# Block 1's mixing units 1 to 3: high and low parts of the input as one moving operand of 512 columns

## The diff under test

For units 1 to 3 of block 1, `h_hi` and `h_lo` lie side by side in one tensor, and a matmul with the high weights streams both, 512 columns, into a whole bank; a second one with the low weights streams `h_hi` into the first half of it. A unit's two halves lie in two banks, 6 and 7 for odd units and 0 and 1 for unit 2. A unit has 32 matmuls instead of 48. ScalarE copies the second halves of the two banks to the destination of the eviction, and VectorE adds the first halves to it and then scales it in a second pass.

```diff
@@ -46,6 +46,7 @@
 TURN_AFTER = [{i + 1: n for i, n in items.items()} for items in ITEM_AFTER]
 ROTATE_AFTER = 10
 RECURRENCE_AFTER = [10, 13]
+JOINED = [(1, 2, 3), ()]
 UNITS_OUT = 4
 LAST_ORDER = (0, 2, 1, 3)
 ROWS = [[0, 1, 2, 3], [0, 2, 3, 1]]
@@ -100,8 +101,8 @@
         w_lo = [sb(f"w_lo{s}", [P, UNIT], F32R) for s in range(SLOTS)]
         x = sb("x", [P, 2, D])
         h = sb("h", [P, KC, T])
-        h_hi = sb("h_hi", [P, KC, T], F32R)
-        h_lo = sb("h_lo", [P, KC, T], F32R)
+        h_both = sb("h_both", [P, KC, 2, T], F32R)
+        h_hi, h_lo = h_both[:, :, 0, :], h_both[:, :, 1, :]
         scratch = sb("scratch", [P, 2, 512])
         gate_s, act = [scratch[:, i, :].rearrange("p (t n) -> p t n", t=2) for i in range(2)]
         act_t = scratch[:, 0, :]
@@ -216,6 +217,7 @@
         near_copied, far_copied = sem("near_copied"), sem("far_copied")
         gsilu, rg_done = sem("gsilu"), sem("rg_done")
         heads_done = sem("heads_done")
+        low_copied = sem("low_copied")
         z_less, z_exp = sem("z_less"), sem("z_exp")
         zero_set = sem("zero_set")
         forget_ready, sig_ready, gate_ready = sem("forget_ready"), sem("sig_ready"), sem("gate_ready")
@@ -261,6 +263,15 @@
         def pair_no(b, L, i, t):
 
             return (4 * L, 4 * LAYERS + 6 * L)[b] + 2 * sum(name[2:] == "B" for name in MIX[b][:i]) + t + 1
+
+        def joined_no(L, i):
+
+            return len(JOINED[0]) * L + JOINED[0].index(i) + 1
+
+        def joined_banks(i):
+
+            at = 6 if i % 2 else 0
+            return banks[:, at:at + 2, :]
 
         def mix_no(b, L, r):
 
@@ -468,6 +479,22 @@
                                         k == 0, k == KC - 1)
                     if c == 0 and between is not None:
                         between()
+                last.then_inc(used, 1)
+
+            def joined(o, hi, lo, w, k):
+
+                both = mm, (o[:, :], hi[:, w], h_both[:, k, :, :].rearrange("p a t -> p (a t)"))
+                low = mm, (o[:, 0:T], lo[:, w], h_hi[:, k, :])
+                for n, (f, args) in enumerate((both, low) if k == 0 else (low, both)):
+                    last = f(*args, start=k == 0 and n == 0, stop=k == KC - 1 and n == 1)
+                return last
+
+            def joined_unit(two, u):
+
+                hi, lo = ready(u)
+                for c in range(2):
+                    for k in range(KC):
+                        last = joined(two[c], hi, lo, slice(k * 256 + c * P, k * 256 + (c + 1) * P), k)
                 last.then_inc(used, 1)
 
             def wide(o, a_hi, a_lo, w, u, start, stop):
@@ -847,7 +874,7 @@
                     if name[2:] == "B":
                         pe.wait_ge(pair_evicted, pair_no(b, L, j, t))
                         return
-                    if not is_pair(name) and j % 2 == t:
+                    if not is_pair(name) and (j % 2 == 0 if j in JOINED[b] else j % 2 == t):
                         pe.wait_ge(evicted, plain_no(b, L, j))
                         return
 
@@ -910,6 +937,10 @@
                 for i in range(1, nunits):
                     if is_pair(MIX[b][i]):
                         pair_unit(b, L, i)
+                    elif i in JOINED[b]:
+                        if i == 3:
+                            pe.wait_ge(evicted, plain_no(b, L, 1))
+                        joined_unit(PX if i % 2 else PB, mix_use(b, L, i))
                     else:
                         wait_bank(b, L, i, i % 2)
                         column_unit(PB[i % 2], mix_use(b, L, i), (lambda: recurrence_turns(b, L)) if b == 1 and i == RECURRENCE_AFTER[b] + 1 else None)
@@ -1218,6 +1249,18 @@
                         hp, tile = i // 2, i % 2
                         fn(h[:, hp, tile * P:(tile + 1) * P], head_bank(b, i)[:, 0:P], ACT.Copy).then_inc(head_copied, 1)
 
+                def copy_low(i):
+
+                    act.wait_ge(used, mix_use(0, L, i) + 1)
+                    src = joined_banks(i)[:, :, T:2 * T]
+                    if MIX1[i] == "nq0":
+                        for c in range(2):
+                            rev = bass.AP(tensor=aq.tensor, offset=aq[:, c, :].offset + T - 1, ap=[aq.ap[0], [-1, 4], [-4, 64]])
+                            ins = fn(rev, src[:, c, :].rearrange("p (r c) -> p r c", c=64), ACT.Copy)
+                    else:
+                        ins = fn({"gk": qk1[:, 1, :, :], "nk0": ak[:, 0:2, :]}[MIX1[i]], src, ACT.Copy)
+                    ins.then_inc(low_copied, 1)
+
                 def split_mixed(r):
                     if b == 1 and r in (0, 3):
                         act.wait_ge(head_copied, item_no(b, L, (4, 8)[r // 3]))
@@ -1268,6 +1311,8 @@
                         copy_head(turned)
                         act.drain()
                         fn(na_sq, h[:, 0:4, :], ACT.Square).then_inc(nsq, 1)
+                    if i in JOINED[b]:
+                        copy_low(i)
                     if not late and not (b == 0 and item == 3):
                         split(mix_use(b, L, i + 3))
                     if b == 0 and i == 0:
@@ -1686,13 +1731,21 @@
                 kind, half = name[:2], int(name[2]) if len(name) > 2 else 0
                 dve.wait_ge(used, mix_use(b, L, i) + 1)
                 src = banks[:, 3:5, 0:T] if i == 0 else PB[i % 2][:, :].rearrange("p (c t) -> p c t", c=2)
+                if i in JOINED[b]:
+                    dve.wait_ge(low_copied, joined_no(L, i))
+                    src = joined_banks(i)[:, :, 0:T]
                 pair = slice(2 * half, 2 * half + 2)
                 if kind == "nq":
 
                     for c in range(2):
                         dst = aq[:, 2 * half + c, :]
                         rev = bass.AP(tensor=dst.tensor, offset=dst.offset + T - 1, ap=[dst.ap[0], [-1, 4], [-4, 64]])
-                        ins = stt(rev, src[:, c, :].rearrange("p (r c) -> p r c", c=64), 0.125, rs[:, :].rearrange("p (r c) -> p r c", c=64),
+                        turned = src[:, c, :].rearrange("p (r c) -> p r c", c=64)
+                        if i in JOINED[b]:
+                            tt(rev, turned, rev, ALU.add)
+                            dve.drain()
+                            turned = rev
+                        ins = stt(rev, turned, 0.125, rs[:, :].rearrange("p (r c) -> p r c", c=64),
                                   ALU.mult, ALU.mult)
                     ins.then_inc(evicted, 1)
                     return
@@ -1700,6 +1753,10 @@
                        "fq": aq[:, 0:2, :], "fk": ak[:, 0:2, :], "dq": aq[:, 2:4, :], "dk": ak[:, 2:4, :],
                        "gq": qk1[:, 0, :, :], "gk": qk1[:, 1, :, :],
                        "hq": qk2[:, 0, pair, :], "hf": qk2[:, 1, pair, :]}[kind]
+                if i in JOINED[b]:
+                    tt(dst, src, dst, ALU.add)
+                    dve.drain()
+                    src = dst
                 if kind in ("gq", "fq", "dq"):
                     stt(dst, src, 0.125, wide(rs[:, None, :], P, 2, T), ALU.mult, ALU.mult).then_inc(evicted, 1)
                 else:
```

## What the kernel has to compute

```python
h = rmsnorm(x, mix_norm)
proj = h @ w_in
na_q, na_k, na_v, g_q, g_k, g_v, g_r, gf_code, gb_code = jnp.split(proj, offsets, axis=-1)
na_o = neighbourhood_attention(split_heads(na_q, 8), split_heads(na_k, 8), split_heads(na_v, 8), na_rpb)
...
qg = split_heads(g_q, 4) * (64 ** -0.5)
kg = split_heads(g_k, 4)
o_fwd = gla_chunked(qg, kg, vg, log_gf, True)
o_bwd = flip(gla_chunked(flip(qg), flip(kg), flip(vg), flip(log_gb), False))
...
x = x + jnp.concatenate([na_o, gla_o], axis=-1) @ w_out
```

## Where the time went without the edit

| | |
|---|---|
| time, median of 3 runs | 1973.68 us (1973.66 to 1974.8) |
| profiled execution, its span | 1971.4 us |
| TensorE matmul busy | 1961.0 us (99%) |
| VectorE busy | 1368.6 us (69%) |
| ScalarE busy | 1047.4 us (53%) |
| from 201 to 241 us (first layer's units 1 to 6): TensorE, VectorE, ScalarE busy | 40.00, 37.50, 23.48 of 40 us |

### One profiled run, no edit

The page is one execution under the profiler, slowest core; times in us unless marked ns, Lnnn a source line. Parts: engine busy times, 40 slices in busy tenths (PEclk is TensorE's granted clock), DMA queues, the critical chain, the costliest instruction groups (busy, mean ns, idle before and its releaser), DMA issues.

```text
span 1971.4 us, 26626 instructions
## 1 busy us (share of the span) xinstructions
PE 1961.0 (99%) x10822; PEld 1651.5 (84%) x10822; DVE 1368.6 (69%) x1690; ACT 1047.4 (53%) x1326; POOL 40.6 (2%) x73
## 2 busy tenths in 40 slices
PE   9999999999999999999999999999999999999998
PEld 8888988888888888888888898888888889888887
DVE  6666986666666697666666679766666667976665
ACT  5545575445544657544644466654454446765444
POOL 0120003000000000000000000000000000000000
PEclk9999999999999999999999999999999999999999
DMA  8765446665666544666566644456656664435662
GB/s 304 252 227 191 167 150 222 226 224 192 219 225 229 185 158 168 214 224 224 182 229 226 228 161 153 140 200 224 224 187 235 226 226 157 173 131 195 225 226 80
DMA packets 146603, 395.69 MB, mean 201 GB/s; under 512 B 82112, under 2 KB 100800, under 8 KB 104112
## 3 DMA queue, kind: packets, MB, share of 16 engines
q1 hardware_dynamic: 144560, 389.85, 57.1%
q0 software_dynamic: 1488, 3.78, 0.6%
q10 hardware_dynamic: 432, 0.35, 0.1%
HBM read 371.92 MB, written 19.66 MB: 199 GB/s over the span
## 4 chain that ended last, share of the span: by engine, by line
PE 90%; DVE 5%; ACT 2%; DVEq 1%; issue 1%; SPq 1%; ACTq 0%; DMA 0%
PE bank L458 84%; DVE w_lo L1386 2%; PE bank L503 1%; PE bank L690 1%; PE bank L705 1%; PE bank L545 1%; DVE arena L1524 1%; SPq L370 1%; PE bank L792 0%; ACT w_hi L956 0%; PE bank L811 0%; PE bank L527 0%; PE bank L626 0%; PE bank L773 0%; PE bank L749 0%
## 5 line engine op out<-in xcount | busy, mean ns | idle before, releaser
L1386 DVE TENSOR_TENSOR w_lo<-raw,w_hi 128x2048 fp32r<-128x2048 f32 x330 | 756.1, 2292 | 384.2 <-ACT w_hi L956 383.7
L956 ACT ACTIVATE w_hi<-raw 128x2048 fp32r<-128x2048 f32 x330 | 629.5, 1909 | 247.0 <-PE bank L458 244.4
L458 PE MATMUL bank<-w_hi,h_hi 128*128 128x512 f32 x1552 | 608.5, 392 | 0.2 <-DVE w_lo L1386 0.2
L458 PE MATMUL bank<-w_hi,h_lo 128*128 128x512 f32 x1552 | 604.3, 389 | 0.0
L458 PE MATMUL bank<-w_lo,h_hi 128*128 128x512 f32 x1552 | 604.1, 389 | 0.0
L458 PEld LDWEIGHTS bank<-w_hi,h_hi 128*128 128x128 f32 x1552 | 291.3, 188 | 63.1 <-DVE w_lo L1386 0.7
L458 PEld LDWEIGHTS bank<-w_hi,h_lo 128*128 128x128 f32 x1552 | 291.3, 188 | 61.0
L458 PEld LDWEIGHTS bank<-w_lo,h_hi 128*128 128x128 f32 x1552 | 291.4, 188 | 59.2
L458 PE MATMUL bank<-w_hi,act_hi 128*128 128x512 f32 x832 | 326.8, 393 | 0.0
L458 PE MATMUL bank<-w_hi,act_lo 128*128 128x512 f32 x832 | 324.2, 390 | 0.0
L458 PE MATMUL bank<-w_lo,act_hi 128*128 128x512 f32 x832 | 323.8, 389 | 0.0
(11 more groups left out here) (238 smaller groups left out, 1370.3 us busy)
## 6 DMA issues: line engine op xcount, KB each, us to landing
raw<-stream SPq DMA_DIRECT2D x331, 1024.0 KB, 4.9
spill<-scratch SPq DMA_DIRECT2D x71, 256.0 KB, 3.6
scratch<-spill SPq DMA_DIRECT2D x71, 256.0 KB, 2.7
arena<-arena SPq DMA_DIRECT2D x32, 64.0 KB, 2.6
arena<-rpb POOLq DMA_DIRECT2D x16, 66.5 KB, 3.8
x<-xt SPq DMA_DIRECT2D x4, 256.0 KB, 5.8
raw<-stream SPq DMA_DIRECT2D x2, 512.0 KB, 6.0
arena<-final_gain POOLq DMA_DIRECT2D x2, 512.0 KB, 5.9
```

The lines of the kernel that those rows point to most:

```text
L458: last = mm(o, a, r, start=start and n == 0, stop=stop and n == len(pairs) - 1)
L956: fn(w_hi[u % SLOTS][:, :], raw[u % RAW][:, :], ACT.Copy).then_inc(hi_done, 1)
L1386: tt(w_lo[u % SLOTS][:, :], raw[u % RAW][:, :], w_hi[u % SLOTS][:, :].bitcast(F32), ALU.subtract).then_inc(lo_done, 1)
```

## Forecast, written ahead of the run

TensorE was taken to bound most of the span, VectorE the first slots of block 1's mixing. Losses of 1.9 to 2.8 us a layer, together 3.8 to 5.6, likeliest 4.9, gave 1978.6 us, range 1976.6 to 1980.6.

## On the chip

Change in run time: +0.27%.

The changed kernel takes 1979.39 us, the median of seven executions (1978.88 to 1979.98), against 1973.68 us before in the same comparison (seven executions too, 1973.31 to 1974.8): 1.0027 times the time before, with a 95% interval from 1.0018 to 1.0037. That is 5.7 us slower. The profiled execution has a span of 1977.5 us, 6.1 us more than the one before.

A forecast was written before the change was run, and what follows sets the result against it.

The forecast's parts named there:

- TensorE's saving is small and goes into waits: Units 1 to 3 of block 1: TensorE saves some 0.2 us a unit, 1 us in six, mostly before waits for VectorE.
- VectorE's added time: Evictions in block 1: about 0.76 us more for units 1 and 3, 1.25 for unit 2, together 2.8 us a layer.
- ScalarE's copies hide in its waits: Evictions of units 1 to 3: ScalarE's copies, about 0.7 us each, fit into its waits for VectorE.
- How TensorE is held up at the span steps: At span step 2 in each layer, the small slack leaves TensorE held up by about 1.9 us.
- How much of VectorE's delay arrives: Block 1's mixing: 1.9 to 2.8 us a layer; in the first layer nearly all 2.8 may arrive through slab transfers.
- The strongest way to the other side: Not slower: VectorE's passes overlap or TensorE's idle slots absorb delay, leaving about 2 us, 1975.7 us; within 0.2% had chance 0.27.

## Looking back

### Why the prediction was right

**The main cause.** VectorE's extra passes are the loss. With the addition alone taken out, and the 512-column matmuls, the banks and ScalarE's copies kept, the kernel took 1973.23 us, as much as the kernel before it (1973.34 us), and TensorE's waits of 1.81 and 0.70 us for VectorE at the second and third step of the recurrence (span steps 1 and 2) were gone. The change itself took 1979.39 us against 1973.68. With the old matmuls and only a second pass on VectorE, the kernel took 1980.5 us; part of that is a wait of 1.4 to 1.5 us a layer for a bank, which the change does not have, so that run supports the cause and does not measure it. At 99% busy TensorE looks like the limit, but from the gate sums (VectorE's running sums of the gate, just ahead of unit 1's eviction) to the slab moves (the transfers of the value slabs) VectorE shows no idle time in the kernel before, and the chain of waits runs through it.

**TensorE's saving is small and goes into waits: right.** About 0.2 us a unit had been expected. A chunk's two matmuls start 0.23 and 0.12 us apart instead of three at 0.12; from the start of the code gates' matmuls, just ahead of unit 1, to the end of unit 2 TensorE takes 12.49 instead of 12.84 us, which is 0.17 us a unit, so about 1 us for six. With the addition taken out, the first slab products came only 0.35 and 0.10 us earlier, as they then waited 0.69 and 0.37 us for their transfers instead of 0.34 and none, and the time was 0.1 us lower, which is within the noise. The Trainium skill, "TensorE: Matmul & The Clock Gate", section "Back-to-back issue gap", adds a fixed 2.5 ns to each isolated matmul's columns; by that formula alone the 16 matmuls saved would be worth an estimated 0.04 us a unit. The trace has 0.17 us, and the measurement decides.

**VectorE's added time, 2.8 us a layer: right in kind, too small.** Units 1 and 3 came out as expected, 0.76 us more each. Unit 2, which is written turned, with a reversed stride, had been put at 1.25 us more and cost 1.60 (2.56 against 0.96 us): before, two passes that overlap, 0.48 us each; after, four passes, with a drain between the two of each half, 0.71 to 0.73 us from start to start over a drain and 0.55 to 0.57 us elsewhere. Two short gaps add 0.19 us: one of 0.07 us in front of unit 1's addition, and 0.12 us in front of unit 2's, where ScalarE's copy ends at 217.36 us and VectorE starts at 217.46. Together 3.31 us, and this is how much later the slab moves start. With units 1 and 3 alone joined the chain is 1.6 us longer, and the kernel took 1976.29 us.

**ScalarE's copies hide in its waits: right but for those 0.12 us.** They took 0.58 us for units 1 and 3 and 1.14 us for unit 2, where about 0.7 each had been put. With the copies kept and the addition gone, the slab moves start only 0.2 us later than before.

**How TensorE is held up at the span steps (the steps of the recurrence behind the units): right in kind.** The prediction put 1.9 us a layer at step 2. Its own rows give 1.7: 2.8 us less the slack of 1.06 us between the end of VectorE's scaling and the step's matmuls. By the same sum the measured 3.31 us give 2.25, and step 2 came 2.29 us later in the first layer. Most of that delay arises one step earlier than was said: in the first layer the waits are 0.40 us at step 0, 1.81 at step 1 and 0.70 at step 2. In the second layer step 2 came 3.13 us later, because the granted clock fell behind the wait at step 1. With seven matmuls that nothing reads filling that wait, it was 2.32 us.

**How much of VectorE's delay arrives: the first layer right, the second too small.** It had been reckoned that the second layer would lose only the 1.9 us at step 2, and the first nearly all of VectorE's delay through the slab moves. The first slab product came 2.92 us later in the first layer and 3.31 in the second, against VectorE's 3.31 and 3.35. In the second layer the kernel before had no wait at that product, so nothing had been put there. The changed kernel has none either: TensorE arrives late by itself. But with the seven matmuls in front of step 1, and the clock at 1.00, that product still came 3.22 us later, after a wait of 0.67 us for its transfer. So the transfers alone would have held it up nearly as long. The sum of both layers is 6.2 us; the times say 5.7 us, where 4.9 had been forecast. So the direction, the range and the main mechanism were right, and the size was short mainly by the turned unit's 0.35 us a layer and by the second layer.

**The strongest way to the other side did not come.** It had VectorE's passes overlap, or idle slots of TensorE take the delay back, with 1975.7 us. The passes on either side of a drain lay 0.71 us and more apart, and TensorE's delay was kept: the one later wait in block 1's mixing, 0.69 us for ScalarE at the last slab product, is 0.69 us before and after.

### What to carry to other kernels

A saving on the busiest engine is worth what the next wait leaves of it: before halving an operand's passes on TensorE, follow the chain of waits through that stage, and price what the change puts on the engine that the chain runs through. A second pass over an eviction costs its whole length plus a drain when its engine never rests (here 0.76 us for a pass of 0.69), and small strided passes cost more apart than overlapped (0.71 to 0.73 us from start to start over a drain, against 0.48). Look also for what hangs on that engine out of sight: here a queue issued the transfers only behind a load that waited for VectorE's subtraction, so in the first layer its delay reached TensorE a second time, as a wait at the first slab product some 22 us after the last one at the span steps.

### What the hardware showed that was not expected

The granted clock of TensorE fell to 0.50, which is 1.2 instead of 2.4 GHz, after one idle stretch of 1.83 us in the second layer: means of 0.88, 0.50 and 0.76 in the three stretches of 2 us from 704 us on. A nearly equal wait of 1.81 us in the first layer left it at 1.00, and so did the two waits of 1.3 to 1.6 us in each layer of the kernel with only a second pass on VectorE. With the second layer's wait filled by seven matmuls the clock stayed at 1.00. The span step behind the wait took 0.97 us instead of 0.63, and the unit after it 6.88 instead of about 5.7. Of these 1.5 us, with the wait filled, 0.70 fell into a wait for VectorE and the rest, 0.8 us, into one for the slab transfers, so no time was gained: 1979.85 us with the wait filled, 1979.39 without. The Trainium skill, "TensorE: Matmul & The Clock Gate", section "What's actually happening", says that the gate follows how busy the engine has been of late and that it grants full rate or half. The trace agrees with the two levels, 1.00 and 0.50. Why one of two nearly equal waits was enough and the other not is left open by these runs.
